# Attention: products times gate straight out of the bank, division one item later, three tiles of weighted exponentials

**Profile.** How to read it: one execution, slowest core, us unless ns; L and a number is a source line. 1 busy time by engine, 2 the same in 40 slices (tenths; PEclk the granted TensorE clock), 3 DMA queues, 4 the chain that set the end, 5 groups by cost and what they waited for, 6 DMA issues and landing times.

```text
span 729.7 us, 12247 instructions; the slowest of 8 cores (721.7 to 729.7 us)
## 1 busy us (share of the span) xinstructions
PE 658.8 (90%) x3868; PEld 347.9 (48%) x3868; DVE 295.5 (40%) x466; ACT 337.2 (46%) x596; POOL 171.5 (24%) x233
## 2 busy tenths in 40 slices
PE   3777877999999999995677999999999999999998
PEld 2444443555555555551232444444455555555554
DVE  1465553330002445454688454555552222112243
ACT  4276664883333323346776777776721111111100
POOL 3100001000006867340000122222223223223210
PEclk9999999999999999998998999999999999999999
DMA  8968758112220123130002444353367876653463
GB/s 190 243 174 116 96 150 126 30 30 36 38 44 11 22 42 44 29 49 11 1 15 37 90 73 60 58 74 59 59 132 187 184 167 143 131 106 59 71 177 149
DMA packets 36270, 64.08 MB, mean 88 GB/s; under 512 B 3665, under 2 KB 18193, under 8 KB 36210
## 3 DMA queue, kind: packets, MB, share of 16 engines
q0 software_dynamic: 17552, 31.27, 28.2%
q1 hardware_dynamic: 18656, 32.05, 16.2%
q10 hardware_dynamic: 2, 0.00, 0.0%
HBM read 82.39 MB, written 12.64 MB: 130 GB/s over the span
## 4 chain that ended last, share of the span: by engine, by line
PE 67%; ACT 11%; issue 8%; DMA 4%; POOL 4%; DVE 4%; ACTq 0%; DVEq 0%; POOLq 0%
PE psum L972 57%; DMA ring<-wts 4%; ACT ga L706 2%; PE psum L1051 2%; PE psum L1077 2%; PE psum L1081 2%; ACT arena L736 2%; ACT ga L681 2%; PE psum L1028 2%; ACT ga L708 1%; PE psum L1067 1%; POOL arena L641 1%; POOL arena L645 1%; POOL arena L649 1%; ACT arena L767 1%
## 5 line engine op out<-in xcount | busy, mean ns | idle before, releaser
L972 PE MATMUL psum<-hT,ring 128*128 128x416 bf16 x2000 | 377.9, 343 | 11.0 <-DVE hT L817 5.5
L972 PEld LDWEIGHTS psum<-hT,ring 128*128 128x128 bf16 x2000 | 193.5, 99 | 173.4 <-issue 29.1
L592 POOL DMA_DIRECT2D ring<-wts x116 | 63.4, 549 | 304.9 <-PE psum L972 291.1
L795 ACT ACTIVATE arena<-psum 128x416 bf16<-128x416 f32 x48 | 24.7, 517 | 122.1 <-PE psum L972 122.0
L736 ACT ACTIVATE arena<-psum 128x1024 bf16<-128x1024 f32 (+1 forms) x70 | 65.2, 932 | 17.9 <-PE psum L1051 15.1
L940 DVE SCALAR_TENSOR_TENSOR arena<-arena,psum 128x416 f32<-128x416 bf16 x48 | 28.2, 588 | 109.1 <-PE psum L972 109.1
L870 DVE TENSOR_TENSOR arena<-arena 128x1024 bf16<-128x1024 bf16 (+1 forms) x70 | 45.0, 648 | 51.4 <-ACT arena L736 36.4
L972 PE MATMUL psum<-ga,ring 128*128 128x416 bf16 x320 | 62.9, 339 | 0.8 <-DMA ring<-wts 0.8
L972 PE MATMUL psum<-gp,ring 128*128 128x416 bf16 x320 | 62.9, 339 | 0.0
L972 PE MATMUL psum<-qm,ring 128*128 128x416 bf16 x320 | 58.4, 339 | 0.0
L898 DVE TENSOR_TENSOR arena<-arena 128x860 f32<-128x860 f32 (+1 forms) x20 | 21.4, 1072 | 74.0 <-ACT arena L760 67.4
(11 more groups left out here) (84 smaller groups left out, 632.5 us busy)
## 6 DMA issues: line engine op xcount, KB each, us to landing
ring<-wts POOLq DMA_DIRECT2D x116, 256.0 KB, 4.4
gp<-x SPq DMA_DIRECT2D x16, 512.0 KB, 14.8
yT<-arena SPq DMA_DIRECT2D x28, 208.0 KB, 2.0
arena<-xT SPq DMA_DIRECT2D x6, 832.0 KB, 5.8
scr<-ga SPq DMA_DIRECT2D x1, 3072.0 KB, 34.1
arena<-scr SPq DMA_DIRECT2D x4, 512.0 KB, 7.8
pw_sb<-xT SPq DMA_DIRECT2D x6, 208.0 KB, 4.4
xrx<-xT SPq DMA_DIRECT2D x6, 208.0 KB, 5.0
```

The lines of the kernel that those rows point to most:

```text
L592: e.dma_start(out=ring[:, i % RING, :], in_=wts[STORED.index((typ, j))]).then_inc(w_in[i % RING], 16)
L795: e.activation(out=th[:, n_m % 2, w, :], in_=pb[b][:, 0:CH], func=AF.Tanh, scale=0.5).then_inc(emptied[b], 1)
L972: ins = e.matmul(pb[b][:, 0:CH], lhsT=wb[:, kc, :], rhs=src[:, kc, cols(c)], start=(kc == 0), stop=(kc == 7))
```

**Starting point.**

| what | value |
|---|---|
| median of 3 runs | 733.7 us (732.4 to 736.34) |
| profiled execution | 731.2 us |
| span of its slowest core (core 4) | 729.7 us |
| PE busy | 658.8 us, 90% of the span |
| ACT busy | 337.2 us, 46% |
| DVE busy | 295.5 us, 40% |
| granted TensorE clock, all cores | 0.981 to 0.991 |

**Computes.**

```python
def sink_attention(q, k, v, bias, sinks, mask):
...
    p = jnp.exp(logits - m)
    denom = jnp.sum(p, axis=-1, keepdims=True) + jnp.exp(s - m)
    out = jnp.einsum('...grqk,...kgd->...qgrd', (p / denom).astype(v.dtype), v)
...
def merge(x, attn_o, ag, pool_o, pg, ma, mp, w_attn_br, w_pool_br, w_out):
    a = (attn_o * jax.nn.silu(ag)) @ w_attn_br
    p = (pool_o * jax.nn.silu(pg)) @ w_pool_br
    return x + (jax.nn.sigmoid(ma) * a + jax.nn.sigmoid(mp) * p) @ w_out
```

**Change tried.** The weighted exponentials `pt` get three tiles in place of four, and the room of the fourth becomes `gated`, one f32 tile. At `norm` of an item VectorE first divides the item before (`gated` times `dsb` into `ga`), then multiplies this item's products in bank 2 by the gate into `gated`, which gives the bank back. Before, it multiplied bank 2 by `dsb`, which gave the bank back, and then by the gate. The last item is divided at the step `residual`, behind the other work that follows the last item. The product of a score tile into `pt` waits for the products of the owner of the score tile three before it, not four.

```diff
-        pt = carve(2048).bitcast(BF16).rearrange("p (i f c) -> p i f c", i=4, f=2)
+        pt = carve(1536).bitcast(BF16).rearrange("p (i f c) -> p i f c", i=3, f=2)
+        gated = carve(512)
...
+            def divide(n):
+
+                t, sq, kb = items[n - 1]
+                q0, nq = item_shape(t, sq)
+                e.wait_ge(*gone(("pv",) + items[n - 1], 0))
+                e.wait_ge(rd_done, n)
+                e.tensor_tensor(out=ga[:, kb * 4:(kb + 1) * 4, q0:q0 + nq], in0=gated[:, 0:4 * nq].rearrange("p (r q) -> p r q", r=4),
+                                in1=dsb[:, n % 2, 0:4 * nq].rearrange("p (r q) -> p r q", r=4), op=ALU.mult).then_inc(ain, 1)
+
...
-                    if n > 4:
-
-                        e.wait_ge(*full(("pv",) + owner[n - 4]))
-                    e.tensor_tensor(out=pt[0:nk, n % 4, :, 0:4 * nq].rearrange("p f (r q) -> p f r q", r=4),
+                    if n > 3:
+
+                        e.wait_ge(*full(("pv",) + owner[n - 3]))
+                    e.tensor_tensor(out=pt[0:nk, n % 3, :, 0:4 * nq].rearrange("p f (r q) -> p f r q", r=4),
...
                     b, u = banks[0]
+                    if n_n:
+                        divide(n_n)
+                    else:
+                        e.wait_ge(*gone(("gate", "ag", 7, NCH - 1)))
                     n_n += 1
-                    ds = dsb[:, n_n % 2, 0:4 * nq]
-                    e.wait_ge(rd_done, n_n)
-                    e.tensor_tensor(out=ds, in0=pb[b][:, 0:4 * nq], in1=ds, op=ALU.mult).then_inc(emptied[b], 1)
-                    e.wait_ge(emptied[b], u)
-                    if n_n == 1:
-                        e.wait_ge(*gone(("gate", "ag", 7, NCH - 1)))
-                    gs = ga[:, kb * 4:(kb + 1) * 4, q0:q0 + nq]
-                    e.tensor_tensor(out=gs, in0=ds.rearrange("p (r q) -> p r q", r=4), in1=gs, op=ALU.mult).then_inc(ain, 1)
+
+                    e.wait_ge(filled[b], u)
+                    if n_n > 1:
+                        e.wait_ge(ain, n_n - 1)
+                    e.tensor_tensor(out=gated[:, 0:4 * nq].rearrange("p (r q) -> p r q", r=4), in0=pb[b][:, 0:4 * nq].rearrange("p (r q) -> p r q", r=4),
+                                    in1=ga[:, kb * 4:(kb + 1) * 4, q0:q0 + nq], op=ALU.mult).then_inc(emptied[b], 1)
+                elif kind == "residual":
+                    divide(n_n)
```

More of the change, by code:

```diff
@@ L1076, in _ @@
                             kk, v_, nk = key_tile(t, sq, kb, kt, hf)
-                            ins = e.matmul(pb[bo][hf * 64:(hf + 1) * 64, 0:W], lhsT=v_, rhs=pt[0:nk, n % 4, hf, 0:W], start=first, stop=last)
+                            ins = e.matmul(pb[bo][hf * 64:(hf + 1) * 64, 0:W], lhsT=v_, rhs=pt[0:nk, n % 3, hf, 0:W], start=first, stop=last)
                         if last:
@@ L1080, in _ @@
                         for hf in range(2):
-                            ins = e.matmul(pb[bd][hf * 64:(hf + 1) * 64, 0:W], lhsT=ones_bf[0:nk, :], rhs=pt[0:nk, n % 4, hf, 0:W], start=False, stop=last)
+                            ins = e.matmul(pb[bd][hf * 64:(hf + 1) * 64, 0:W], lhsT=ones_bf[0:nk, :], rhs=pt[0:nk, n % 3, hf, 0:W], start=False, stop=last)
                         if last:
```

**Outcome.** The edit hardly moved the run time (+0.4%).

| | before | after |
|---|---|---|
| median of 20 runs | 733.66 us | 736.7 us |
| ratio to before, 95% interval | | 1.004 (1.0028 to 1.0051) |
| span of the slowest core (profile) | 729.7 us | 735.6 us |
| first to 15th item of attention, median of 8 cores | 71.3 us | 74.0 us |
| 15th to 36th item, median of 8 cores | 128.3 us | 128.3 us |

The kernel became 3.0 us slower. The last two lines are worked out from each core's timeline: the time from the first matmul of the sums (L1067 before, L1082 after) of one item to that of another. The first 15 items, those with the pooling work between them, take 2.7 us more; the 21 behind them take what they took.

The account below looks back on a forecast made before the run. TensorE was taken to bound attention from 400 to 545 us, ScalarE's exponential to give the longest wait from 340 to 400 us. The sum 733.7 - 3 (reciprocal wait) + 2.3 (later release) gave about 733 us; predicted 732.8, range 728.5 to 737.5.

Parts of the forecast that it names:

- The part from 400 to 545 us: Later attention: TensorE is busy 141.86 of 145 us, so an earlier free bank gives back little of the remaining 3.1 us.
- The division ahead of the release: Attention with pooling work: bank 2 comes back about 0.7 us later in two to four places, 1.5 to 3 us lost.
- The removed wait for the reciprocal: VectorE's 8.2 us in 9 waits, 340 to 400 us: a quarter to a half pays, 2 to 4 us gained.
- The third tile: Second score product waits for the running item's products, which end about with the exponential: nothing to half a microsecond.
- The last division: After the last item, while TensorE already projects the next gates: costs nothing.
- The way to slower: VectorE behind in most of 14 first items, each paying 0.7 us; with third tile 10 us less 3 gained: 740 us.
- the 0.5% that had the greatest chance: Whole kernel: a time within 0.5% of the kernel before, chance 0.52; faster 0.28, slower 0.20.

**Why the prediction was right or wrong.**

Items are counted from 1 in the order in which attention takes them; the bank is the PSUM bank of the products with the values, which VectorE empties. The main cause of the loss is the order of VectorE's two passes: the division of the item before stands ahead of the product that gives the bank back, so where VectorE is behind with the pooling passes the bank comes back one pass later and TensorE stands still. With only this order turned round (the intermediate kept in bf16 in the gate's place) the kernel took 732.05 us; with the order of the change, the same intermediate and the fourth tile back it took 736.49 us, beside the kernel before at 734.33 us. The changed kernel itself took 736.7 us against 733.66 us.

- **The part from 400 to 545 us can give back little.** Right. Items 15 to 36 take 128.3 us in all six kernels.
- **The division ahead of the release loses 1.5 to 3 us, the length of one pass in two to four places; 2.3 us in the sum.** This is the step that failed. The mechanism was right and the place too, but the order costs twice that: 4.4 to 4.7 us by the times of the kernels with either order (732.05 against 736.49 and 736.7 us), 5.1 us over the first 15 items (68.9 against 74.0 us). The part that the step priced is about as it said: the three items that end in a wait for the bank (7, 9 and 12) are 2.4 us longer with the division in front, and the waits ahead of items 8, 10 and 13 are 0.40, 2.05 and 1.73 us in place of none, 0.90 and 0.93. The other half, 2.5 us, lies in items 10, 13 and 14, into which TensorE's low clock falls, and for that the sum had no term. (Some 0.4 us of it isn't the clock: on the cores where they run at the full clock, items 13 and 14 take 4.79 and 4.95 us with the division in front and 4.59 and 4.76 us with the release first. The last 0.2 us of the 5.1 us lie in item 1.)
- **The clock, left out of the sum.** Around these waits TensorE runs at 0.50 of its clock, 1.2 in place of 2.4 GHz. Item 10 takes 4.12 us at the full clock and 4.94 to 5.20 us with the low level in it; it was long on 5 of 8 cores before (wait of 1.32 us ahead of it), on all 8 as changed (2.05 us) and on none of 16 in the two kernels that release first (0.90 and 1.02 us). Item 14 takes 6.3 to 6.7 us instead of 4.95 us on 7 of 8 cores as changed and on 1 of 8 before; on core 4 the low level that begins at the wait ahead of item 13 lasted about 3 us before and over 9 us after. Against the kernel before, items 13 and 14 together are 1.7 us longer in the median, more than the growth of the waits. That the longer waits cause it is likely and not shown: item 14 was long on 15 of 16 cores in the two kernels with the division in front and on 12 of 32 in the four without, but with three tiles alone it was so on 4 of 8 cores with unchanged waits. The Trainium skill, "TensorE: Matmul & The Clock Gate", section "A second HAM failure mode: psum-queue depth-cycling" (HAM is its name for what gates the clock), tells of another kernel in which short idles between groups of matmuls made the clock switch back and forth; the trace agrees in that the level here drops around waits of 1.3 to 2.1 us between such groups.
- **The removed wait for the reciprocal pays a quarter to a half of its 8.2 us, 2 to 4 us.** Not in the changed kernel, where next to nothing of it is left: item 7 is 0.17 us shorter and no other is by more than 0.01 us. VectorE's wait itself is worth nothing that can be measured: a kernel that releases the bank first and then waits for the reciprocal of the same item (732.69 us) is as fast as one that also puts the division off (732.05 us). What pays is that the bank no longer comes back behind the reciprocal: both kernels lie 1.6 to 2.3 us below the kernel before beside them (734.33 us), and 2.4 to 2.6 us over the first 15 items. That is the size that the sum took, but it is had only with nothing in front of the release, and the change put the division there.
- **The third tile costs nothing to half a microsecond.** Not contradicted: with three tiles alone the kernel took 735.16 us, ratio 1.001 (0.9993 to 1.0028), with the waits for the bank unchanged and 71.4 us for items 1 to 15 against 71.3. By the times alone up to 2 us isn't ruled out.
- **The last division costs nothing.** Consistent with the rest from item 36 to the end, 196.3 us in the median of the cores both before and after.
- **The way to slower: VectorE behind in most of the first 14 items, 740 us.** It didn't come: TensorE waited for the bank in three places on every core, and in a fourth on two cores.

The sum was 733.7 - 3 + 2.3 = 733 us. By the runs, over the first 15 items, a release that neither waits for the reciprocal nor stands behind the division is worth 2.4 us, and the division in front of it costs 5.1 us: 2.7 us more, which is what these items grew by, of the 3.0 us measured. The time lay in the range, and within the 0.5% that had the greatest chance, but on the other side of the kernel before than forecast, because the division in front of the release was priced at its own length and the clock wasn't counted.

**What to carry to other kernels.**

When an engine is in order and sometimes behind, the pass that frees a resource for the bottleneck goes first among the passes that are ready, and deferred work goes behind it: here turning two passes of 0.69 us round took the kernel from 736.7 to 732.05 us. A wait of an engine that isn't the bottleneck is worth only what the bottleneck waits for in that place: behind the release of the bank VectorE's wait for the reciprocal cost nothing that could be measured (732.69 against 732.05 us), and a release moved ahead of it gained about 2 us. And where a stage already shows the low clock around its waits, a longer wait may cost its own length once more, or not, from core to core: count that as a chance.

**What the runs showed of the hardware.**

- VectorE takes its instructions in the order of the program, also when a later one is ready and it stands idle. In the kernel with the release first, core 0, the division of item 8 had its reciprocal at 372.85 us and its product at 372.92 us; VectorE then sat idle for 0.41 us until the score product at 373.93 us, and ran the division only at 378.95 us, behind the pooling passes. The Trainium skill says so in "TensorE: Matmul & The Clock Gate", section "Architectural detail: the array is 16× 32×32, not 1× 128×128" ("ACT/DVE are strict FIFO"); the trace agrees.
- A product of 128x512 from a bank with a bf16 gate takes 0.69 us whether it leaves as f32 (changed kernel) or bf16 (release first), and a division from SBUF takes 0.68 to 0.69 us with an f32 (changed) or bf16 (release first) first operand: the form of the intermediate moved no time.
- The waits for the bank repeat to 0.01 us on all 8 cores, while the low clock behind them differs from core to core in one and the same execution (changed kernel, item 14: 4.95 us on core 3, 6.32 to 6.67 us on the others, with 1.73 us ahead of item 13 on all; kernel before, item 10: 4.12 us on cores 1, 3 and 5, 4.94 to 5.04 us on the others, with 1.32 us ahead of it on all).
